# Mixer weights cast by the engines instead of by DMA, and the second tile's rows turned by DMA, in a hybrid decoder layer on eight cores

**Trace summary.** One profiled execution on the slowest core, in us unless ns is written; L12 is line 12 of the kernel. 1 busy time (PEld: TensorE's weight loads), 2 busy tenths in 40 slices (PEclk: granted clock), 3 DMA queues, 4 the chain that ended last, 5 costly groups with the idle time before them and its releaser, 6 DMA issues.

```text
span 1693.8 us, 26591 instructions; the slowest of 8 cores (1689.6 to 1693.8 us)
## 1 busy us (share of the span) xinstructions
PE 1667.3 (98%) x7970; PEld 757.5 (45%) x8127; DVE 942.9 (56%) x1390; ACT 720.6 (43%) x1405; POOL 512.5 (30%) x669
## 2 busy tenths in 40 slices
PE   8999999999999999999999999999999999999998
PEld 3444444444444444444444444444444444444444
DVE  2445464545545454627737647557377375574773
ACT  4446354444535363534515425335245153352451
POOL 3322323232232313223313414324134143242340
PEclk9999999999999999999999999999999999999999
DMA  9966152544435231466718318256174182371421
GB/s 163 165 171 143 51 150 44 156 63 148 76 118 100 78 104 50 125 211 194 217 50 240 134 71 240 88 158 203 63 225 149 44 255 100 132 216 63 149 88 50
DMA packets 118938, 222.19 MB, mean 131 GB/s; under 512 B 65280, under 2 KB 65536, under 8 KB 118272
## 3 DMA queue, kind: packets, MB, share of 16 engines
q1 hardware_dynamic: 111040, 189.40, 35.5%
q0 software_dynamic: 7472, 30.41, 11.5%
q10 hardware_dynamic: 288, 0.68, 0.2%
HBM read 194.24 MB, written 59.24 MB: 150 GB/s over the span
## 4 chain that ended last, share of the span: by engine, by line
PE 94%; DMA 3%; issue 1%; DVE 1%; POOL 0%; ACT 0%; SPq 0%; POOLq 0%; DVEq 0%; ACTq 0%
PE ps L306 90%; DMA s_wA<-wst 2%; PE ps L348 1%; PE ps L330 1%; DMA s_row<-x 1%; PE ps L356 1%; PE ps L398 1%; DVE s_tmps L837 0%; POOL s_rs L872 0%; ACT s_tmps L628 0%; ACT s_junk L493 0%; DVE s_row L676 0%; POOL s_wA L865 0%; DVE s_xs L659 0%; POOL s_act L933 0%
## 5 line engine op out<-in xcount | busy, mean ns | idle before, releaser
L306 PE MATMUL ps<-s_act,s_wA 128*128 128x512 bf16 x5320 | 1175.7, 379 | 10.5 <-issue 2.4
L306 PEld LDWEIGHTS ps<-s_act,s_wA 128*128 128x128 bf16 x5440 | 528.3, 98 | 653.5 <-issue 25.8
L837 DVE SCALAR_TENSOR_TENSOR s_tmps<-ps,s_cst,s_tmps 128x511 f32<-128x511 f32 x704 | 479.1, 743 | 125.4 <-ACT s_tmps L628 124.0
L306 PE MATMUL ps<-s_wA,s_act 128*128 128x512 bf16 (+1 forms) x1906 | 416.8, 377 | 3.0 <-issue 0.3
L967 POOL TENSOR_TENSOR s_act<-s_tmps 128x512 bf16<-128x512 f32 x176 | 225.4, 1280 | 271.4 <-ACT s_tmps L604 269.7
L306 PEld LDWEIGHTS ps<-s_wA,s_act 128*128 128x128 bf16 x1942 | 189.5, 98 | 227.6 <-issue 5.9
L493 ACT ACTIVATE s_junk<-s_row 128x1024 bf16<-128x1024 f32 (+1 forms) x98 | 101.8, 1039 | 344.0 <-DVE s_row L676 323.4
L628 ACT ACTIVATE s_tmps<-ps,s_cst 128x512 f32<-128x512 f32 x352 | 225.5, 687 | 33.2 <-PE ps L306 32.9
L676 DVE TENSOR_TENSOR s_row<-ps,s_row 128x512 f32<-128x512 f32 x126 | 84.7, 689 | 253.7 <-PE ps L306 248.1
L760 DVE TENSOR_TENSOR s_tmps<-ps,s_tmps 128x512 f32<-128x512 f32 x128 | 88.6, 692 | 205.7 <-PE ps L306 192.9
L872 POOL TENSOR_TENSOR s_rs<-s_rs,s_mhalf 128x1 f32<-128x1 f32 x96 | 69.5, 724 | 362.1 <-DVE s_rs L651 356.7
(11 more groups left out here) (62 smaller groups left out, 514.7 us busy)
## 6 DMA issues: line engine op xcount, KB each, us to landing
s_wA<-wsc SPq DMA_DIRECT2D x176, 512.0 KB, 4.2
s_row<-x SPq DMA_DIRECT2D x32, 512.0 KB, 6.7
hmid<-s_row SPq DMA_DIRECT2D x32, 512.0 KB, 2.7
s_row<-hmid SPq DMA_DIRECT2D x32, 512.0 KB, 8.4
out<-s_row SPq DMA_DIRECT2D x31, 512.0 KB, 2.7
wsc<-wup POOLq DMA_DIRECT2D x11, 1024.0 KB, 9.5
s_wA<-wst POOLq DMA_DIRECT2D x12, 768.0 KB, 19.6
hnorm<-s_xs SPq DMA_DIRECT2D x32, 256.0 KB, 2.6
```

The lines of the kernel that those rows point to most:

```text
L306: ins = e.matmul(out, l, r, start=first and i == 0, stop=last and i == n - 1)
L837: e.scalar_tensor_tensor(out=a, in0=bank(("f", t, m))[:, 0:T - lo], scalar=cc(C_FW + m * 3 + kk), in1=a, op0=ALU.mult, op1=ALU.add).then_i ...
```

**Starting point.**

| | us |
|---|---|
| median of 3 runs | 1692.55 (1692.28 to 1694.55) |
| the profiled execution | 1695.71 |
| its span on the slowest core, which the rows show | 1693.8 |
| TensorE busy in the span | 1667.3 (98%) |
| VectorE, ScalarE, GpSimd busy | 942.9, 720.6, 512.5 |

**Computes.**

```python
D_MODEL = 1024; BATCH = 8; SEQ = 4096; HEAD_DIM = 64; N_HEADS = 8; N_KV_HEADS = 2; WINDOW = 128
D_FF = 2816; FFN_CONV_K = 3

def reference(x, ...):
    h = x
    xn = rms_norm(h, mix_norm[l])
    proj = jnp.einsum("bsd,dp->bsp", xn, w_in[l]) + b_in[l]
    q, k, v, cb, cc, cx, ga, gc = jnp.split(proj, splits, axis=-1)
    attn = sliding_window_attention(q, k, v, sinks[l])
    conv = cb * causal_depthwise_conv(cc * cx, conv_w[l])
    merged = (jax.nn.sigmoid(ga) * jnp.einsum("bsc,cd->bsd", attn, w_attn_branch[l])
              + jax.nn.sigmoid(gc) * jnp.einsum("bsc,cd->bsd", conv, w_conv_branch[l]))
    h = h + jnp.einsum("bsd,de->bse", merged, w_out[l])
    hn = rms_norm(h, ffn_norm[l])
    up = causal_depthwise_conv(jnp.einsum("bsd,df->bsf", hn, w_up[l]), ffn_conv_w[l])
    gate, val = jnp.split(up, 2, axis=-1)
    h = h + jnp.einsum("bsf,fd->bsd", jax.nn.silu(gate) * val, w_down[l])
    return rms_norm(h, final_norm)
```

**Modification.** The 50 weight items are now loaded by SyncE's queue as fp32, one by one, into 128 x 1,024 buffers that are idle in the first tile (`stage`): four of the row buffers, the room of `w_out` in `wA`, the second half of `nT`, the `PT` and `QT` tiles and `g_row[1]`. GpSimd, VectorE or ScalarE (`CASTER`) then casts each into `wA`, at fixed places of its program; the load into a buffer waits for the cast of the item that was there before. The second tile's rows are loaded after item 36, normalized in the gate columns 4 to 7 of the first tile and turned by DMA transposes, each issued behind the load of one of the last four items; TensorE turns only the first tile's rows. TensorE waits for the casts of all 8 items of `w_out` before its first product with them. The load of `g_row[0]` moves from ScalarE's queue to SyncE's, behind the first two row loads, that of `g_row[1]` behind the last cast, and the first tile's norms on VectorE are ordered differently.

```diff
-GROUPS = [(0, 2), (2, 4), (4, 6)] + [(6 + 3 * c, 9 + 3 * c) for c in range(12)] + [(42, 46), (46, 50)]
-NPE = 2
+
+STAGE = ([("R0", "R1", "R2", "R3", "W0", "W1", "W2", "W3")[i % 8] for i in range(32)]
+         + [("N0", "N1", "P0", "P1", "Q0")[i % 5] for i in range(10)]
+         + [("P0", "P1", "Q0", "G1")[i % 4] for i in range(8)])
+CASTER = ["dve" if i in (6, 8, 10, 12) else "pool" for i in range(26)] + [("pool", "act", "dve")[i % 3] for i in range(24)]
...
-TURN_AT = (4, 5, 6, 6)
-
-
-
-BY_ACT = [(0, 0), (0, 1), (0, 2), (0, 3), (0, 4), (0, 6)] + [(1, i) for i in range(8)]
-BY_DVE = [(0, 5), (0, 7)]
+BY_ACT = (0, 1, 2, 3, 4, 6)
+BY_DVE = (5, 7)
 
...
+def stage_use(i):
+
+    return STAGE[:i + 1].count(STAGE[i])
+
+
+def stage_before(i):
+
+    return [j for j in range(i) if STAGE[j] == STAGE[i]][-1] if stage_use(i) > 1 else None
 
...
-                for i in range(4):
-                    if t + 1 < NPE and 2 * s + hh == TURN_AT[i]:
-                        order += [("tr", t + 1, 2 * i), ("tr", t + 1, 2 * i + 1)]
...
+        def cast(i):
+
+            return {"pool": cast_pool, "act": cast_act, "dve": cast_dve}[CASTER[i]], CASTER[:i + 1].count(CASTER[i])
+
+        def stage(i):
+
+            kind, k = STAGE[i][0], int(STAGE[i][1])
+            if kind == "R":
+                return rows[4 + k][:]
+            if kind == "G":
+                return g_row[1][:]
+            if kind == "W":
+                units = wA[:, I_OUT + 2 * k:I_OUT + 2 * k + 2, :]
+            elif kind == "N":
+                units = nT[1][:, 4 * k:4 * k + 4, :]
+            else:
+                units = PT[k] if kind == "P" else QT
+            return units.rearrange("p i n -> p (i n)").bitcast(F32)
+
...
+        def square_at(t, c):
+
+            if t == 0:
+                return c - 3 if 3 <= c < 7 else None
+            return c // 2 if c % 2 == 0 else None
+
+        def norm_at(t, c):
+
+            if t == 0:
+                return c - 4 if c >= 4 else None
+            return c // 2 if c % 2 == 1 else None
+
...
                 def weights(t, i):
                     if t == 0:
-                        e.wait_ge(w_in[group_of(i)], 16)
+                        e.wait_ge(*cast(i))
                     return wA[:, i, :]
...
-                    if t < NPE:
-                        e.wait_ge(tr_act, len([b for b in BY_ACT if b[0] <= t]))
-                        e.wait_ge(tr_dve, len([b for b in BY_DVE if b[0] <= t]))
+                    if t == 0:
+                        e.wait_ge(tr_act, len(BY_ACT))
+                        e.wait_ge(tr_dve, len(BY_DVE))
                     else:
                         for s in range(4):
-                            e.wait_ge(turned[s], 16 * (t - NPE + 1))
...
                     if t == 0:
-                        e.wait_ge(w_in[group_of(I_OUT)], 16)
-                        e.wait_ge(w_in[group_of(I_OUT + 7)], 16)
+                        for i in range(I_OUT, I_OUT + 8):
+                            e.wait_ge(*cast(i))
...
-                        for i in range(4):
-                            if t + 1 < NPE and 2 * s + hh == TURN_AT[i]:
-                                turn(t + 1, i)
...
-                e.dma_start(out=g_row[0][:], in_=gr_d[0]).then_inc(g_in[0], 16)
...
+                def cast_item(i):
+                    e.wait_ge(stage_in[STAGE[i]], 16 * stage_use(i))
+                    if i >= I_OUT:
+                        e.wait_ge(*cast(28 + (i - I_OUT) // 2))
+                    e.activation(out=wA[:, i, :], in_=stage(i), func=AF.Copy).then_inc(cast_act, 1)
...
-                turned_rows(0)
+                for s in range(4):
+                    squares1(0, s)
+                for i in BY_ACT:
+                    turned_act(0, i)
...
-                        if NPE <= t + 1 < ntiles and c % 2 == 0:
-                            squares1(t + 1, c // 2)
-                    if t + 1 < NPE:
-                        turned_rows(t + 1)
+                        if t == 0:
+                            cast_item(27 + 3 * c)
+                        if t + 1 < ntiles and square_at(t, c) is not None:
+                            squares1(t + 1, square_at(t, c))
...
-                    if t + 1 >= NPE:
-                        e.wait_ge(turned[s], 16 * (min(t + 1, ntiles - 1) - NPE + 1))
-                    else:
-                        e.wait_ge(*filled(("tr", t + 1, 2 * s + 1)))
+                    e.wait_ge(turned[s], 16 * min(t + 1, ntiles - 1))
...
-                for s in range(4):
-                    variance(1, 0, s, var1)
-                    if s > 0:
-                        norm1(0, s - 1)
+                def cast_item(i):
+                    e.wait_ge(stage_in[STAGE[i]], 16 * stage_use(i))
+                    if i >= I_OUT:
+                        e.wait_ge(*cast(28 + (i - I_OUT) // 2))
+                    e.tensor_copy(out=wA[:, i, :], in_=stage(i)).then_inc(cast_dve, 1)
+
+                variance(1, 0, 0, var1)
+                norm1(0, 0)
+                variance(1, 0, 1, var1)
+                variance(1, 0, 2, var1)
+                norm1(0, 1)
+                variance(1, 0, 3, var1)
+                norm1(0, 2)
                 norm1(0, 3)
-                for tt, i in BY_DVE:
+                for i in BY_DVE:
                     turned_dve(0, i)
+                for i in (6, 8, 10):
+                    cast_item(i)
...
+                    if t == 0:
+                        cast_item(12)
                     mask(t, 0)
...
-                        if NPE <= t + 1 < ntiles:
-                            if c % 2 == 0:
-                                variance(1, t + 1, c // 2, var1)
-                            else:
-                                norm1(t + 1, c // 2)
+                        if t == 0:
+                            cast_item(28 + 3 * c)
+                        if t + 1 < ntiles:
+                            if norm_at(t, c) is not None:
+                                norm1(t + 1, norm_at(t, c))
+                            if square_at(t, c) is not None:
+                                variance(1, t + 1, square_at(t, c), var1)
                     e.wait_ge(normed1, 4 * t + 4)
                     for s in range(4):
                         wout_add(t, s)
-                        if s > 0 and t + 1 >= NPE:
+                        if s > 0:
...
-                def cast_group(i):
-                    a, b = GROUPS[i]
-                    e.dma_start(out=wA[:, a:b, :], in_=wst_d[a:b].rearrange("i p n -> p i n")).then_inc(w_in[i], 16)
+                def cast_item(i):
+                    e.wait_ge(stage_in[STAGE[i]], 16 * stage_use(i))
+                    if i >= I_OUT:
+                        e.wait_ge(*cast(28 + (i - I_OUT) // 2))
+                    e.tensor_copy(out=wA[:, i, :], in_=stage(i)).then_inc(cast_pool, 1)
...
-                root(0, var1, 1, root1)
-                e.wait_ge(row_in[1], 16)
-                cast_group(0)
-                root(1, var1, 2, root1)
-                root(2, var1, 3, root1)
-                e.wait_ge(row_in[3], 16)
-                cast_group(1)
-                root(3, var1, 4, root1)
-                cast_group(2)
                 for c in range(2):
                     e.tensor_copy(out=ccx[c][:, 0:2], in_=hal[:, c, :]).then_inc(halo_in, 1)
-                for i in range(3, 7):
-                    cast_group(i)
+                for s in range(4):
+                    root(s, var1, s + 1, root1)
+                for i in (0, 1, 2, 3, 4, 5, 7, 9, 11, 13):
+                    cast_item(i)
...
-                        if t == 0 and c == 0:
-                            cast_group(7)
                         if t == 0:
-                            cast_group(8 + c)
+                            cast_item(14 + 3 * c)
                         e.wait_ge(ccx_done, n)
                         if n > 2:
                             e.wait_ge(convT_done, n - 2)
                         e.tensor_scalar(out=tmps[:, 2 + c % 2, :], in0=cx[:, 2:T + 2], scalar1=cc(C_CW + c * 3 + 2),
                                         scalar2=0.0, op0=ALU.mult, op1=ALU.add).then_inc(ctap2, 1)
+                        if t == 0:
+                            cast_item(15 + 3 * c)
                         e.wait_ge(ctap0, n)
                         e.tensor_copy(out=hal[:, c, :], in_=cx[:, T:T + 2]).then_inc(hal_saved, 1)
                         if n + 2 <= 4 * ntiles:
                             if n + 2 > 4:
                                 e.wait_ge(hal_saved, n - 2)
                             e.tensor_copy(out=cx[:, 0:2], in_=hal[:, (c + 2) % 4, :]).then_inc(halo_in, 1)
+                        if t == 0:
+                            cast_item(16 + 3 * c)
                         if 1 <= t <= 6 and c != 1 and 3 * (t - 1) + (c + 1) // 2 < 17:
                             i = 3 * (t - 1) + (c + 1) // 2
                             if i < 11:
...
```

(101 more changed lines are left out.)

**Outcome.** New time over old: 1.0074, so slower.

The changed kernel is slower: 1.0074 times the kernel before (95% interval 1.0050 to 1.0098), about 12.5 us. Its undisturbed runs took 1705.29 and 1705.53 us; the median of all five, 1731.1 us, holds three runs in which some cores ran at a lower clock, and is not used here. The profiled execution took 1705.29 us, with a span of 1703.7 us on the slowest core against 1693.8 us.

A forecast was written before the change was run, and what follows sets the result against it. The prediction took TensorE, 98% busy, to bound the kernel. The front's 3.6 us, plus the 1.4 us left of 6.4 after 3 us of new wait and 2 us for the clock, gave -5.0 us: 1687.5 us, range 1683.5 to 1694.0.

The forecast's parts named there:

- this wait, with its place and its reason: Ahead of the w_out products: last block loaded behind the third turn, cast on VectorE after the last gate product; 3 us.
- The front, 3.6 us to be won: Before the first convolution product: products about 2 us earlier without GpSimd's DMA issues, and 1.6 us of waits gone.
- The convolution stage, nothing lost: First tile's convolution: GpSimd's three casts, 4.1 us, fit a step of 5.13 us at the least, so no loss.
- a rival, casts of over 2 us there: Convolution steps: GpSimd's casts beside VectorE overrun the step, some 8 us of starved products, about 1698 us; slower given 0.13.
- The step to the second tile, 6.4 us to be won less 2 us for the clock: First tile's 99.4 us against 93.04: late rows, turning and slower clock removed, 6.4 us; slower clock after the new wait, 2 us.

**Why the prediction was wrong.**

The prediction was 1687.5 us, 5.0 us faster; the kernel became about 12.5 us slower in the runs. In the profiles the second tile's convolution starts 9.4 us later on the slowest cores, and 10.2 us later on average over the eight.

The main cause is one wait: TensorE stands idle ahead of the first tile's `w_out` products until the last of the 50 weight items is loaded and cast, for 9.0 us on the slowest core and for 6.1 to 9.0, on average 7.2, over all cores. The prediction had this wait, with its place and its reason, and put it at 3 us; this term of its sum failed most. It counted the one load behind the third turn and the cast on VectorE. It left out that the last 13 items go through six buffers, each free only after a cast that stands at a fixed place in a gate column. SyncE's queue stood 22.3 us between 60 and 120 us until such casts of GpSimd and ScalarE were done, the DMA engines' share fell to 0.57 from 90 to 98 us, and the last loads then had to run one after the other, so that these engines were busy again, at 0.89, in the wait itself. Two edits of order alone, with the same bytes, buffers and number of casts, show it: with the last four loads ahead of the turns the wait was 4.2 to 6.2 us over the cores and the time 1.0063 times that before, and with the one buffer that is idle from the start used early as well 2.2 to 3.4 us and 1.0043. The intervals of these times overlap with that of the changed kernel (1.0050 to 1.0098); the waits are what tells them apart. Without the 2 MB of the second tile's rows the wait stayed at 5.9 to 8.0 us and the time at 1.0077, so these bytes were not what held the last items back.

The second cause is the convolution stage, which the prediction put at no loss: it took 3.6 us more on the slowest core and 5.2 us more on average.

Point by point:

- **The front, 3.6 us to be won: wrong, 0.2 us.** GpSimd issued no DMA there any more and TensorE did not wait for weights. (The row of the first product names a cast as what ended its wait, but the same 1.16 us pass there on every core of both kernels.) But the last root, though it started at 15.84 us instead of 16.70, took 1.50 us instead of 1.09, the last norm on VectorE took 1.96 us instead of 1.28 beside GpSimd's first casts, and the 40 products took 10.48 us at a granted clock of 0.84 of full speed over them. On six cores of the same execution they took 8.79 us, so this part depends on the clock of the core. There was also less to win than the slowest core showed: the 12.4 us from the first product to the first convolution product were 10.8 to 11.2 us on five of the eight cores of the kernel before. On average the convolution began 0.3 us earlier.
- **The convolution stage, nothing lost: wrong, 3.6 us on the slowest core, 5.2 on average.** The prediction asked whether GpSimd had time for three casts in a step, and by their length it had: 1.04 to 1.50 us each in that stage. What it took as a rival, casts of over 2 us there, did not come. Two other things did. VectorE's own tap and mask got slow beside the casts, 0.75 to 1.36 us and 0.68 to 1.47 us, on every core. With those casts back on DMA the two took 0.75 and 0.68 us. And GpSimd stood at the casts of items 13 and 14, whose loads were late, while its own first tap was due: on core 1 the tap came 2.5 us after its input was ready. On the slowest core TensorE waited three times, 0.9 to 1.4 us each, for the banks that VectorE empties; on the six cores that began the stage early the first of these waits was 2.3 to 3.4 us. Only with both gone, twelve casts back on DMA and item 13 cast behind the tap, did the stage take 26.8 to 27.4 us on all cores (26.3 to 26.6 before); with the casts back on DMA alone it took 31.0 to 33.9. What the late casts cost by themselves is not shown, as no run moved item 13 alone. "SBUF — State Buffer" of the Trainium skill, under Who interferes with whom, says that a VectorE instruction with two SBUF inputs contends with a GpSimd instruction that reads SBUF; the trace agrees, as the tap and the mask have two inputs in SBUF, while the last convolution product, one of whose inputs is in PSUM, stayed at 0.75 us.
- **The step to the second tile, 6.4 us to be won less 2 us for the clock: right in kind, too large, 3.4 us on the slowest core and 1.8 on average.** From the first `w_out` product to the second tile's convolution it took 27.80 us instead of 31.17. The 6.4 us were the first tile of the slowest core, 99.4 us against 93.04 for its second; the other seven cores of the kernel before took 96.6 to 98.5 us, so that only 3.6 to 5.5 us were there to be won. That core alone was held back by the clock (0.87 of full speed from 111 to 122 us). The clock after the new wait cost more than the 2 us put down for it: the `w_out` products took 16.8 us at a granted clock of 0.83 behind the wait of 9.0 us, and 13.97 us behind waits of 2.2 to 2.4 us, on five cores of the run with the idle buffer used early.

The sum as measured on the slowest cores is -0.2 + 3.6 + 9.3 - 3.4 = +9.4 us, against -3.6 + 0 + 3 - 4.4 = -5.0 foretold; on average over the eight cores it is -0.3 + 5.2 + 7.1 - 1.8 = +10.2 us. The 12.5 us of the runs compare the slowest core of each execution; what they hold beyond these sums is put to no stage.

Two things stay open. One is what holds the 2.2 to 3.4 us of the wait that no edit removed. The other is how much of the convolution loss can be had back: with those casts by DMA, and item 13 moved behind the tap, the stage was 27.1 us, but the DMA engines were full (share 1.02 to 1.04 from 50 to 76 us) and TensorE waited 1.3 and 4.2 us for weights in the gates; the kernel took 1703.8 us. In the kernel before, the DMA engines are at 1.06 from 34 to 60 us and TensorE meets no wait on weights there, so the traces show no free time in that stage for the change to collect.

**What to carry to other kernels.**

When a stream is staged through a few reused buffers, its end is not found from bytes and casts per stage alone, but by following each buffer: load issued, landed, cast at its place in the engine's program, next load. Work that shares an in-order queue with the last loads (here turns that wait for norms) is to stand behind them. Before casts are moved to GpSimd, look not at GpSimd's free time alone but at which VectorE instructions run beside it, whether they read two operands from SBUF, and which of GpSimd's own instructions will stand behind a cast whose load is late. And read more than the slowest core before a stage's loss is taken as something to be won.

**What the runs showed of the hardware.**

- VectorE's instructions with two SBUF inputs took 1.36 instead of 0.75 us (128x512 fp32) and 1.47 instead of 0.68 us (128x1,024 bf16) beside GpSimd's casts. The next tap, of the same form as the first, ran while GpSimd stood idle and took 0.75 us. GpSimd lost too: a cast that began while a mask was running took 1.50 us instead of 1.04. The Trainium skill's "SBUF — State Buffer", under SBUF: two separate sides, says that whichever of the two starts first has the shared ports for the whole instruction and the other is blocked; the trace fits: a mask that met a cast grew by 0.8 us, less than the cast's own 1.04.
- DMA transposes of 128x1,024 bf16 landed in 3.1 us in the quiet stretches, but in a median of 6.4 us, 8.8 at most, among the last weight loads, and one of them took 4.34 us in SyncE's queue instead of 1.22, which held up the load behind it.
- A plain fp32 load does not cost the DMA engines less than the cast on the way did: 305 GB/s at a share of 0.97 in the changed kernel's convolution, against 161 GB/s written, thus an estimate of 322 read, at 1.06 before. (The profile counts a casting DMA by what it writes: GpSimd's queue moved 13.1 MB less in the changed kernel, which is 50 items in bf16.)
